# Moving half of the weight tiles of a split-precision feed-forward stage to other offsets in SBUF

**Profile.** The page is one execution under the profiler, slowest core; times in us unless marked ns, Lnnn a source line. Parts: engine busy times, 40 slices in busy tenths (PEclk is TensorE's granted clock), DMA queues, the critical chain, the costliest instruction groups (busy, mean ns, idle before and its releaser), DMA issues.

```text
span 3086.6 us, 60420 instructions
## 1 busy us (share of the span) xinstructions
PE 3071.5 (100%) x25932; PEld 3040.4 (99%) x25932; DVE 1858.2 (60%) x2032; ACT 1603.2 (52%) x2085; POOL 0.2 (0%) x4
## 2 busy tenths in 40 slices
PE   9999999999999999999999999999999999999999
PEld 9999999999999999999999999999999999999999
DVE  7655555544555478765555455557667666766664
ACT  7654544333443366754443344446556665656663
POOL 0000000000000000000000000000000000000000
PEclk9999999999999999999999999999999999999999
DMA  7345555645556555565566565656656656656554
GB/s 241 116 127 177 177 177 177 197 157 174 178 178 201 155 175 174 172 201 190 192 211 196 170 196 194 216 179 172 178 171 175 173 172 192 177 172 178 172 164 149
DMA packets 530944, 551.10 MB, mean 179 GB/s; under 512 B 15472, under 2 KB 524528, under 8 KB 529648
## 3 DMA queue, kind: packets, MB, share of 16 engines
q1 hardware_dynamic: 530800, 549.00, 57.1%
HBM read 541.56 MB, written 2.10 MB: 176 GB/s over the span
## 4 chain that ended last, share of the span: by engine, by line
PE 95%; ACT 2%; DVE 2%; issue 1%; DMA 0%; SPq 0%; DVEq 0%; ACTq 0%
PE ps L675 87%; PE ps L745 2%; PE ps L1099 1%; PE ps L1011 1%; PE ps L813 1%; PE ps L1002 1%; PE ps L1019 0%; PE ps L923 0%; ACT w_hi L1127 0%; PE ps L981 0%; ACT w_hi L1134 0%; PE ps L844 0%; PE ps L818 0%; DVE w_lo L1656 0%; DMA raw<-mla_w_in_dram 0%
## 5 line engine op out<-in xcount | busy, mean ns | idle before, releaser
L675 PE MATMUL ps<-x_all,w_hi 128*128 128x256 f32 (+1 forms) x11672 | 2062.7, 281 | 7.3 <-DVE xb L2044 3.8
L675 PEld LDWEIGHTS ps<-x_all,w_hi 128*128 128x128 f32 x11672 | 1782.2, 188 | 16.7 <-issue 10.3
L675 PE MATMUL ps<-x_all,w_lo 128*128 128x256 f32 (+1 forms) x5836 | 1634.6, 280 | 0.0
L675 PEld LDWEIGHTS ps<-x_all,w_lo 128*128 128x128 f32 x5836 | 1098.2, 188 | 0.0
L1656 DVE TENSOR_TENSOR w_lo<-raw,w_hi 128x1024 fp32r<-128x1024 f32 (+3 forms) x496 | 651.0, 1314 | 547.6 <-ACT w_hi L1134 547.5
L1134 ACT ACTIVATE w_hi<-raw 128x1024 fp32r<-128x1024 f32 (+3 forms) x496 | 560.2, 1131 | 643.5 <-PE ps L675 626.5
L1650 DVE TENSOR_TENSOR w_lo<-raw,w_hi 128x1024 fp32r<-128x1024 f32 (+2 forms) x496 | 595.5, 1202 | 486.1 <-ACT w_hi L1127 482.3
L1127 ACT ACTIVATE w_hi<-raw 128x1024 fp32r<-128x1024 f32 (+2 forms) x496 | 513.3, 1037 | 367.1 <-PE ps L675 363.7
L675 PE MATMUL ps<-hid_hi,w_lo 128*128 128x272 f32 (+1 forms) x1408 | 397.4, 282 | 0.0
L675 PE MATMUL ps<-hid_hi,w_hi 128*128 128x272 f32 (+1 forms) x1408 | 397.0, 282 | 0.0
L675 PE MATMUL ps<-hid_lo,w_hi 128*128 128x272 f32 (+1 forms) x1408 | 396.5, 282 | 0.0
(11 more groups left out here) (290 smaller groups left out, 2092.4 us busy)
## 6 DMA issues: line engine op xcount, KB each, us to landing
raw<-ffn_w_gu_dram SPq DMA_DIRECT2D x176, 1024.0 KB, 5.1
raw<-w_in_dram SPq DMA_DIRECT2D x128, 1024.0 KB, 5.5
raw<-ffn_w_down_dram SPq DMA_DIRECT2D x64, 1408.0 KB, 6.5
raw<-w_out_dram SPq DMA_DIRECT2D x32, 1024.0 KB, 5.4
raw<-lru_w_in_dram SPq DMA_DIRECT2D x24, 1024.0 KB, 5.5
raw<-mla_w_o_dram SPq DMA_DIRECT2D x16, 1024.0 KB, 5.4
raw<-lru_w_o_dram SPq DMA_DIRECT2D x16, 1024.0 KB, 5.5
raw<-lru_y_gates_dram SPq DMA_DIRECT2D x8, 1280.0 KB, 5.5
```

What stands on the lines that cost most here:

```text
L675: mm = pe.matmul(out, l, r, start=first and k == 0 and i == 0, stop=last and k == kn - 1 and i == 2)
```

**Timings so far.**

- time, median of 3 runs: 3089.21 us (3088.91 to 3091.22)
- span of the profiled execution: 3086.6 us
- TensorE matmul busy: 3071.5 us (100%), 25932 instructions
- VectorE busy: 1858.2 us (60%)
- ScalarE busy: 1603.2 us (52%)
- chain that ended last, TensorE's share: 95% (87% in the matmuls of `use_slot`, L675)
- bytes moved by DMA: 551.10 MB, mean 179 GB/s

**Task.**

```python
D_MODEL = 2048
SEQ = 256
N_META = 16
D_FF = -(-8 * D_MODEL // (3 * 256)) * 256      # 5632

def swiglu(h, w_gu, w_down):
    g, u = jnp.split(h @ w_gu, 2, axis=-1)
    return (jax.nn.silu(g) * u) @ w_down
...
        h = h + mix
        h = h + swiglu(rms_norm(h, norm_ffn[layer]), ffn_w_gu[layer], ffn_w_down[layer])
```

**Modification.** In the gate and up turns the tiles of the 3rd and 4th slot, in `w_hi` and `w_lo` alike, begin 32 and 8 elements further on in the first half of a feed-forward layer, and 24 and 56 in the second: 128, 32, 96 and 224 bytes. A moved first half would overlap the second half of the tile two slots before, which isn't moved, so its rounding now waits for `slot_done` instead of `slot_half`. Rounding, subtraction and matmuls all take the shift from `shift_of`.

```diff
         FURTHER = range(LRU.n + 4, LRU.n + 8)
+        APART = {up_place(f, half).n + 2 + i: (32, 8, 24, 56)[2 * half + i]
+                 for f in range(2) for half in range(2) for i in range(2)}
 
         def shift_of(n):
-            return 16 if n in FURTHER else 0
+            return 16 if n in FURTHER else APART.get(n, 0)
...
                 if n >= 2:
-                    act.wait_ge(slot_done if wider or n in VF_SLOTS or n in FURTHER[:2] else slot_half, n - 1 + 4 * rn)
+                    act.wait_ge(slot_done if wider or n in VF_SLOTS or n in FURTHER[:2] or n in APART else slot_half, n - 1 + 4 * rn)
```

**Effect.** The kernel now needs 0.78% more time.

The kernel after takes 3112.97 us (median, 3112.74 to 3114.11) against 3089.48 us before on the same chip: 1.0078 times as long, 95% interval 1.0067 to 1.0090, or 23.5 us more. The spans of the two profiled executions, 3086.6 and 3112.3 us, differ by 25.7 us.

What follows compares the result with a forecast made beforehand. The prediction took TensorE, busy throughout the gate and up turns, to bound the kernel. Later rounding at 0 and the tiles' place at 2 us more gave 3091.2 us, between 3082 and 3099.

Steps and rivals of the forecast that it cites:

- The later rounding: Gate and up turns: a tile rounded only from slot_done has 5.92 us until needed, so 0 us.
- The place of the tiles: Gate and up turns, both layers: 4224 moved matmuls, 0.75 x 4224 x 1.3 ns = 4.1 us, half taken, 2 us.
- The 1.3 ns: Extra per matmul for a worse place, from the down stage's 124.6 ns, whose inputs lie otherwise.
- The rule that went with it: Gate and up turns: shifts of 32, 96 and 224 bytes, no multiple of 64, might bring the down stage's pace.
- Whether inputs or weights matter: Down-stage comparison: rows don't tell the inputs' place from the weights', so half of 4.1 us was taken, 2 us.
- The strongest way to slower: Gate and up turns: every moved tile meets twice the 1.3 ns penalty, 4224 x 2.6 ns = 11 us, 3100 us.

**Why the prediction was wrong.**

**The outcome.** The change made the kernel 23.5 us slower (3089.5 to 3113.0 us), where 2 us more were forecast and the range ended at 3099. The weights come in slots (one tile of `w_hi` and `w_lo`, 48 matmuls), four to a turn; the change moves the 3rd and 4th. The main cause: moving the 3rd slot spoiled the start of the second feed-forward layer, where the kernel makes one row block, the first behind the layer's sum of squares, as matmuls of 128 columns instead of 256; with this split block in its old place the fast pace follows. From there TensorE ran at 117.7 instead of 113.3 ns per 256-column matmul, at the same granted clock of 1.00, and kept this pace through all slots of that half, moved or not (8.7 us), through the untouched down stage (4.7 us) and into the first two slots of the other half (0.4 us), until that half's moved tiles ended it: some 14 of the 25.7 us between the two spans. It is shown by intervention: splitting one more row block in a later, unmoved tile brought the changed kernel from 3112.97 to 3102.13 us, and taking the split block out of the kernel before, with no tile moved, gave the same slow pace and 3114.56 us. With the 4th slot of that half moved but not the 3rd, the unmoved slots stayed at 113.3 to 113.5 ns.

**The later rounding: right.** The prediction said that it costs nothing, because a tile has 5.92 us until it is needed. With the later waits alone the kernel took 3089.2 us against 3089.4.

**The place of the tiles, layer 1: right in kind, undersized.** The prediction priced three of four shifts at 1.3 ns per matmul and halved the sum to 2 us for both layers. Layer 1 alone lost 4.7 us: the tiles moved by 96 and 128 bytes took 126.5 to 126.7 ns instead of 123.3, about 3.3 ns more, those moved by 224 bytes 1.9 ns more, those by 32 nothing. The 1.3 ns was read from the down stage, whose inputs begin at several different distances in turn (rows of 1088 bytes, one behind the other), so it was an average and not the price of one distance. It was also read too low: the stretch used, 541 to 670 us, begins 27 us before the down stage's matmuls, which by their starts take 125.2 ns, 1.9 more than 123.3; with that the sum would have come out 1 us higher. The rule that went with it (shifts that are no multiple of 64 bytes pay) was wrong both ways: 32 bytes were free in this layer, behind a tile moved by 128, and 128 bytes were not. Whether inputs or weights matter was left open, and halved for that; moving the inputs back by 128 bytes instead gave the same 126.6 ns in every slot of layer 1, so the inputs' place matters as much, as it would if the distance between the two counts.

**The place of the tiles, layer 2: undersized.** Its second half lost 6.1 us in moved tiles: 120.0 ns (96 bytes) and 118.1 ns (224 bytes) for 113.3. Started in the fast pace, with one more row block split in the first half, it still took as much (119.9 and 118.2 ns), so this part isn't the inherited pace. In the first half of that run the tiles moved by 128 bytes cost nothing (113.4 ns) and those by 32 bytes took 117.4 ns, 2 us in sum; so about 2 of the 14 us above would be paid in the fast pace too.

**The step that failed.** The sum counted only the 4224 matmuls of moved tiles and took the pace of a matmul for a property of its operands. It depends also on the pace at which TensorE's stream arrives: of the 25.7 us, 9.5 lie in layer 2 in tiles that weren't moved (4.3 in the first half, 4.7 in its down stage, 0.5 in the second half), and the prediction put these at nothing. When only the first half of layer 2 was moved, 11 slots by 128 bytes and 11 by 32 slowed some 6240 matmuls, to 3115.05 us. The strongest way to slower that the prediction named, twice 1.3 ns on every moved tile, 3100 us, was still of this kind. The trace of before had the second pace in sight. Two windows of it, in slots of the same shape, both just behind the same 16 small matmuls (ahead of these the second has four of another kind):

```profile
2407.00:2422.00 15.00, 15.00 (x135) 1.00 0.54 149
2457.00:2472.00 15.00, 15.00 (x130) 1.00 0.49 143
```

Five matmuls fewer in 15 us, three whole slots of 5.65 instead of 5.44 us, with no operand moved and no wait.

**What stays open.** What inside TensorE holds a pace isn't shown by a profile; nor is why a tile moved by 32 bytes runs at its layer's old pace in layer 1 behind a tile moved by 128 bytes, but takes 117.4 ns in layer 2 there, and 120.0 ns behind an unmoved one.

**What to carry to other kernels.**

Where an engine is busy throughout, a change that adds no work and no wait can still change the pace of what is already there; so compare paces by stage, in untouched stages too, and look in the trace of before for equal work at two paces. Where two paces of the same stream exist, a small irregularity (here one block made as 128-column matmuls) can decide hundreds of microseconds of work behind it; before a tile is moved, see whether such a spot lies in it. Making all operands alike is no safe rule: giving one operand of the second block's output projections the distance of the others made the kernel 8 us slower. In these projections, 3.7 us of it, its irregularity had been what ended the slow pace; the rest isn't explained.

**What the runs showed of the hardware.**

- The same stream of 256-column matmuls, each with its weight load, ran at 113.3 or at 117.8 ns per matmul (272 or 282.7 cycles of the 2.4 GHz level), both steady for hundreds of microseconds; with 272 columns, unmoved tiles ran at 123.3 to 123.5 ns behind moved ones too.
- Where weights and moving inputs lie in SBUF changes the pace: from 123.3 to as much as 126.7 ns with 272 columns, by moving either of the two. The Trainium skill (TensorE: Matmul & The Clock Gate, Step-by-step: what each phase is for) says that TensorE reads weights and moving inputs through two independent ports, so that a weight load takes no read bandwidth from the running matmul. By that alone the place of one operand would not be expected to matter; here it does, by up to 3.4 ns per matmul, and the measurement decides. Whether it acts by way of the reads isn't shown.
- A split row block turned TensorE from 117.8 to 113.3 ns within one tile, and the pace then held; behind a split block in a tile moved by 128 bytes it stayed at 117.8 ns.
- With `head_hl`, an input of the second block's output projections, at 224 bytes, ten runs of one kernel spread from 3091.89 to 3099.28 us, those of before from 3088.16 to 3089.86. A pace that is settled anew at each start would do that; it was not traced.
